# Four chunks of an input projection fed together, and a last pass cut into 640, 320 and 128 columns

### What is the reference?

```python
def mixer(h, conv_hist, pool_hist, pos0, w_in, ...):
    proj = jnp.einsum('btd,de->bte', h, w_in)
    a, gate, xb = proj[..., :C_CONV], proj[..., C_CONV:2 * C_CONV], proj[..., 2 * C_CONV:]
    u = a * jax.nn.sigmoid(gate)
    u_full = jnp.concatenate([conv_hist.astype(u.dtype), u], axis=1)
    c = jax.nn.silu(head_layernorm(depthwise_causal_conv(u_full, w_dw, b_dw), ln_g, ln_b))
    p = multiscale_pool(pool_hist.astype(xb.dtype), xb, pos0, w_pool, pool_scale)
    y = jnp.einsum('bte,ed->btd', jnp.concatenate([c, p], axis=-1), w_out)
...
    xp = xp + mixer(rmsnorm(xp, norm_mix_g[l]), ...)
    xp = xp + sq_relu_mlp(rmsnorm(xp, norm_ffn_g[l]), w_up[l], w_down[l])
...
y_prompt = rmsnorm(xp, final_norm_g)[:, N_META:]
```

### What was edited?

At the start, four chunks (g0, g1, a0, a1) are loaded in quarters, each with four pieces of all four, and each arriving piece of x is multiplied by all four at once, into four banks; the fourth of them joins in the second block at its sixth piece. The 94 columns of the four chunks share one bank. Squares are taken for two pieces at a time, values are scaled by the row factor on their own before they meet the gate, and banks are given by a table. The last columns of x (xs2) are loaded after the fourth piece of the first block. Chunk x7 follows at once, and MAIN's first half is put in another order; the ring's next loads wait for the first R.

At the end, the passes have 640, 320 and 128 columns in place of 576, 384 and 128. The 640 are taken as 128 and then 512, and the last up block computes its first 512 columns last. The 128-column pass has groups of 4, 4, 4, 3 and 1 rows, the last one behind the sums of the first three groups. The scalings of the 320 columns are spread over these groups.

The diff, in its core; most removed lines, which stand in the kernel above, are left out:

```diff
 NG, GF = 4, 16
-CA, CB0, CC0 = (512, 576), (0, 384), (384, 128)
+CA, CB0, CC0 = (448, 640), (0, 320), (320, 128)
+PASS_A = [(960, 128), (448, 512)]
+ROWS_C = [(0, 4), (4, 4), (8, 4), (12, 3), (15, 1)]
 NLATE = 7
-FIRST = [("g", 0), ("a", 0), ("g", 1), ("a", 1), ("g", 2)]
-MAIN = [("x", 7), ("x", 6), ("cv", 0), ("g", 3), ("ln", 0), ("a", 3), ("cv", 1), ("x", 5), ("ln", 1), ("g", 4),
-        ("cv", 2), ("a", 4), ("ln", 2), ("pm", 3), ("x", 4), ("cv", 3), ("g", 5), ("ln", 3), ("a", 5), ("cv", 4), ("pm", 2), ("g", 6),
+def up_blocks(g, f):
+    return (1, 2, 0) if (g, f) == (NG - 1, GF - 1) else (0, 1, 2)
+FIRST = [("g", 0), ("g", 1), ("a", 0), ("a", 1)]
+MAIN = [("x", 6), ("g", 2), ("cv", 0), ("a", 2), ("ln", 0), ("g", 3), ("cv", 1), ("a", 3), ("ln", 1), ("x", 5), ("cv", 2),
+        ("g", 4), ("ln", 2), ("pm", 3), ("a", 4), ("x", 4), ("cv", 3), ("g", 5), ("ln", 3), ("a", 5), ("cv", 4), ("pm", 2), ("g", 6),
         ("ln", 4), ("a", 6), ("cv", 5), ("x", 3), ("ln", 5), ("g", 7), ("cv", 6), ("a", 7), ("ln", 6), ("x", 2), ("x", 1),
         ("cv", 7), ("pm", 1), ("ln", 7), ("x", 0), ("pm", 0)]
-CHUNKS = FIRST + [("a", 2)] + [it for it in MAIN if it[0] in "gax"]
-MIXED = [("a", 2, 0), ("g", 0, 2), ("a", 2, 1), ("a", 0, 2), ("g", 1, 2), ("a", 1, 2), ("g", 2, 2), ("a", 2, 2)]
+CHUNKS = FIRST + [("x", 7)] + [it for it in MAIN if it[0] in "gax"]
 ROW = {"a": 0, "g": CC, "x": 2 * CC}
-GATE_ORDER = [(j, tb) for tb in range(3) for j in range(3)] + [(j, tb) for j in range(3, 8) for tb in range(3)]
+GATE_FIRST = [(0, 0), (0, 2), (0, 1), (1, 0), (1, 2), (1, 1)]
+GATE_ORDER = GATE_FIRST + [(j, tb) for j in range(2, 8) for tb in range(3)]
+JOIN, SUM0, SUM2 = 5, 1, 7
...
                 eng.dma_start(out=XS0[:, 2 * i:2 * i + 2, :], in_=xs0_d[i].rearrange("p (c t) -> p c t", c=2)).then_inc(s_x0[i], 16)
-            eng.wait_ge(s_w[3], 16)
-            eng.dma_start(out=XS2, in_=xs2_d.rearrange("p (c t) -> p c t", c=16)).then_inc(s_x2, 16)
+                if i == 3:
+                    eng.dma_start(out=XS2, in_=xs2_d.rearrange("p (c t) -> p c t", c=16)).then_inc(s_x2, 16)
             for i in range(8):
                 eng.dma_start(out=XS1[:, 2 * i:2 * i + 2, :], in_=xs1_d[i].rearrange("p (c t) -> p c t", c=2)).then_inc(s_x1[i], 16)
...
+            for q in range(4):
+                eng.dma_start(out=WQ[:, :, q, :], in_=wq_d[q].rearrange("p (n e) -> p n e", n=4)).then_inc(s_wq[q], 16)
...
+            eng.wait_ge(s_x1[2], 16)
+            load_w(4)
+            eng.wait_ge(s_x1[6], 16)
             load_w(5)
+            for j in range(3):
+                load_hist(j)
             eng.wait_ge(s_x1[7], 16)
             load_w(6)
+            eng.dma_start(out=WP, in_=wpool_d.rearrange("p (g k d) -> p g k d", g=4, k=2)).then_inc(s_wp, 16)
             load_w(7)
             load_w(8)
+            eng.wait_ge(s_r, 64)
+            n = 0
             for kind, j in MAIN:
                 if kind == "g":
...
+            def sum_pairs(tb):
+                b = begin(("ss", 0, tb))
+                eng.wait_ge(s_acc, ACN[(tb, 7)])
+                eng.matmul(bank(b), onesf, ACCP[tb][:, 0:512], start=True, stop=False)
+                eng.matmul(bank(b), onesf, ACCP[tb][:, 512:1024], start=False, stop=True).then_inc(s_unit, 1)
+            def scaled(tb, c):
+                if c % 2 == 0:
+                    eng.wait_ge(s_hta, 8 * tb + c // 2 + 1)
+                else:
+                    eng.wait_ge(s_htd, HTD[(tb, c // 2)])
             eng.wait_ge(s_const, 6)
             for c in range(16):
+                if c % 4 == 0:
+                    eng.wait_ge(s_wq[c // 4], 16)
+                scaled(0, c)
+                for n, (kind, j) in enumerate(FIRST):
+                    b = begin((kind, j, 0))
+                    ins = eng.matmul(bank(b), W16[n][:, c, :], HT[:, c, 0:512], start=(c == 0), stop=(c == 15))
                     if c == 15:
                         ins.then_inc(s_unit, 1)
+            for c in range(16):
+                scaled(1, c)
+                for n, (kind, j) in enumerate(FIRST):
+                    if n == 3 and c < JOIN:
+                        continue
+                    b = begin((kind, j, 1)) if c == (JOIN if n == 3 else 0) else BANK[(kind, j, 1)]
+                    for k in range(JOIN + 1) if n == 3 and c == JOIN else (c,):
+                        ins = eng.matmul(bank(b), W16[n][:, k, :], HT[:, k, 512:1024], start=(k == 0), stop=(k == 15))
+                    if c == 15:
+                        ins.then_inc(s_unit, 1)
+                if c == SUM0:
+                    sum_pairs(0)
+                if c == SUM2:
+                    b = begin(("ss", 0, 2))
+                    eng.wait_ge(s_acc, ACN[2])
+                    eng.matmul(bank(b, 94), onesf, ACC2, start=True, stop=True).then_inc(s_unit, 1)
+                    b = begin("four")
+                    for n in range(4):
+                        for k in range(16):
+                            ins = eng.matmul(bank(b)[:, 94 * n:94 * n + 94], W16[n][:, k, :], HT[:, k, 1024:NCOL], start=(k == 0),
+                                             stop=(k == 15))
+                    ins.then_inc(s_unit, 1)
+            slot = weights(4)
+            b = begin(("x", 7, 0))
+            for c in range(16):
+                ins = eng.matmul(bank(b), W16[slot][:, c, :], HT[:, c, 0:512], start=(c == 0), stop=(c == 15))
+                if c == 7:
+                    sum_pairs(1)
+            ins.then_inc(s_unit, 1)
+            proj(("x", 7, 1), slot, 1)
+            proj(("x", 7, 2), slot, 2)
...
-                    for tb, (c0, n) in enumerate(TBK):
+                    for tb in up_blocks(g, f):
+                        c0, n = TBK[tb]
                         if g == 0 and f == 0:
...
-                for tb in (1, 2):
-                    c0, n = TBK[tb]
+                for k, (c0, n) in enumerate(PASS_A):
                     if d == 0:
-                        eng.wait_ge(s_at, 48 * (NG - 1) + 48)
-                    b = begin(("da", d, tb))
+                        eng.wait_ge(s_at, 48 * NG - 1 + k)
+                    b = begin(("da", d, k))
                     last_down(bank(b, n), wd, c0, n).then_inc(s_unit, 1)
...
+            c0, n = CC0
+            def rows_c(q):
+                d0, nd = ROWS_C[q]
+                b = begin(("dc", q))
+                for i in range(nd):
+                    ins = last_down(bank(b)[:, n * i:n * i + n], last_block(d0 + i), c0, n)
+                    if q == 0 and i == 2:
+                        last_squares(0, *CB0, ACC_B)
+                ins.then_inc(s_unit, 1)
             for q in range(4):
+                rows_c(q)
             b = begin(("ss", 2, 3))
             eng.wait_ge(s_acc, ACC_C)
             for i in range(4):
+                eng.matmul(bank(b, n), onesf, ACC4[:, n * i:n * i + n], start=(i == 0), stop=False)
+            rows_c(4)
+            eng.wait_ge(s_sq, SQ_LAST[("c", 3)])
+            for i in range(3):
+                eng.matmul(bank(b, n), onesf, SQL[1][:, n * i:n * i + n], start=False, stop=False)
+            eng.wait_ge(s_sq, SQ_LAST[("c", 4)])
+            eng.matmul(bank(b, n), onesf, SQL[0][:, 0:n], start=False, stop=True).then_inc(s_unit, 1)
...
+            for p in range(8):
+                prepare(0, p)
+                if p == 4:
+                    eng.wait_ge(s_x2, 16)
+                    eng.activation(out=SQ2.rearrange("p (c t) -> p c t", c=16), in_=XS2, func=AF.Square).then_inc(s_sq, 1)
+            for p in range(8):
+                prepare(1, p)
+                if p == 1:
+                    rsqrt_row(0, 0)
+                if p == 5:
+                    rsqrt_row(0, 2)
+            rsqrt_row(0, 1)
             tables(SIGM)
+            for j, tb in GATE_FIRST:
+                sigmoid(j, tb)
...
+            for q, (d0, nd) in enumerate(ROWS_C):
                 eng.wait_ge(s_read["dve"], RANK[("dc", q)])
+                src = X1Q[d0 // 4].rearrange("p (d t) -> p d t", d=4)[:, d0 % 4:d0 % 4 + nd, c0:c0 + n]
+                dst = SQL[q % 2][:, 0:n * nd] if q else ACC4
+                last_square("c", q, src, dst.rearrange("p (d t) -> p d t", d=nd))
                 if q == 0:
                     last_rsqrt(0, *CB0)
                 if q < 3:
                     eng.wait_ge(s_sq, SQ_LAST[("c", q)])
+                    times_g(d0, nd)
             last_rsqrt(3, c0, n)
...
+            def prepare(tb, p):
+                src = (XS0, XS1)[tb]
+                eng.wait_ge((s_x0, s_x1)[tb][p], 16)
+                eng.tensor_scalar(out=HT[:, 2 * p + 1, 512 * tb:512 * tb + 512], in0=src[:, 2 * p + 1, :],
+                                  scalar1=GV[:, 0, 2 * p + 1:2 * p + 2], scalar2=None, op0=ALU.mult).then_inc(s_htd, 1)
+                for i in ([p - 1] if p >= 2 else []) + ([7] if p == 7 else []):
+                    add_square(ACCP[tb], SQP[i % 2], SQN[(tb, i)])
...
+            def scale_a(j, tb):
+                c0, n = TB[tb]
```

(139 more changed lines are left out.)

217 lines of the change are left out of this document (57 added, 160 removed).

### What does the profiler show before the change?

How to read it: one execution, slowest core, us unless ns; L and a number is a source line. 1 busy time by engine, 2 the same in 40 slices (tenths; PEclk the granted TensorE clock), 3 DMA queues, 4 the chain that set the end, 5 groups by cost and what they waited for, 6 DMA issues and landing times.

```text
span 1358.5 us, 23403 instructions; the slowest of 8 cores (1353.8 to 1358.5 us)
## 1 busy us (share of the span) xinstructions
PE 1312.1 (97%) x9210; PEld 654.7 (48%) x9210; DVE 448.8 (33%) x805; ACT 320.7 (24%) x598; POOL 118.6 (9%) x211
## 2 busy tenths in 40 slices
PE   3979999999999999999999999999999999999996
PEld 1444455444444444444444444444444444444565
DVE  3664756644332121221212212222122221223375
ACT  4615665643341110000111000012100001111123
POOL 1221121000000000000000000000000000001000
PEclk9999999999999999999999999999999999999998
DMA  8979675587467444444444444443444434447033
GB/s 188 230 149 194 118 151 101 120 228 171 68 106 129 78 65 76 72 69 78 65 76 74 67 78 66 75 74 67 78 66 75 76 65 78 68 73 125 1 140 124
DMA packets 42218, 135.94 MB, mean 100 GB/s; under 512 B 4688, under 2 KB 10960, under 8 KB 41680
## 3 DMA queue, kind: packets, MB, share of 16 engines
q0 software_dynamic: 25488, 89.73, 40.2%
q1 hardware_dynamic: 16624, 44.73, 11.6%
HBM read 201.37 MB, written 12.11 MB: 157 GB/s over the span
## 4 chain that ended last, share of the span: by engine, by line
PE 91%; DMA 2%; DVE 2%; issue 2%; ACT 1%; SPq 0%; POOL 0%; DVEq 0%; ACTq 0%; POOLq 0%
PE psum L567 35%; PE psum L577 26%; PE psum L519 9%; PE psum L431 8%; PE psum L590 8%; PE psum L488 3%; PE psum L465 1%; DMA arena<-arena 1%; DMA arena<-xs 1%; PE psum L512 0%; POOL arena L367 0%; DVE arena L939 0%; SPq L302 0%; PE psum L438 0%; DVE arena L1061 0%
## 5 line engine op out<-in xcount | busy, mean ns | idle before, releaser
L567 PE MATMUL psum<-arena 128*128 128x512 bf16 (+1 forms) x3072 | 472.9, 317 | 0.0
L577 PE MATMUL psum<-arena 128*128 128x512 bf16 (+1 forms) x2304 | 354.4, 317 | 0.0
L567 PEld LDWEIGHTS psum<-arena 128*128 128x128 bf16 x3072 | 230.6, 98 | 242.3 <-issue 1.1
L791 ACT ACTIVATE arena<-arena 128x512 bf16<-128x512 f32 (+1 forms) x192 | 90.0, 499 | 733.1 <-DVE arena L1044 733.1
L577 PEld LDWEIGHTS psum<-arena 128*128 128x128 bf16 x2304 | 172.9, 98 | 181.3
L1044 DVE SCALAR_TENSOR_TENSOR arena<-psum,arena 128x512 f32<-128x512 f32 (+1 forms) x192 | 96.9, 532 | 374.5 <-PE psum L567 369.4
L1018 DVE TENSOR_TENSOR arena<-psum,arena 128x512 f32<-128x512 f32 (+1 forms) x192 | 98.0, 533 | 340.5 <-PE psum L577 281.1
L431 PE MATMUL psum<-arena 128*128 128x512 bf16 (+1 forms) x1056 | 167.0, 318 | 2.8 <-DVE arena L896 2.1
L431 PEld LDWEIGHTS psum<-arena 128*128 128x128 bf16 x1056 | 83.2, 98 | 85.3 <-issue 7.5
L590 PE MATMUL psum<-arena 128*128 128x64 bf16 (+3 forms) x1024 | 119.1, 279 | 1.5 <-ACT arena L791 1.5
L519 PE MATMUL psum<-arena 128*128 128x512 bf16 (+1 forms) x768 | 118.3, 317 | 0.4 <-DVE arena L914 0.4
(11 more groups left out here) (70 smaller groups left out, 481.3 us busy)
## 6 DMA issues: line engine op xcount, KB each, us to landing
arena<-w_up POOLq DMA_DIRECT2D x64, 512.0 KB, 5.2
arena<-w_down POOLq DMA_DIRECT2D x64, 512.0 KB, 5.2
arena<-arena SPq DMA_DIRECT2D x32, 400.0 KB, 7.9
arena<-w_in POOLq DMA_DIRECT2D x24, 512.0 KB, 9.9
arena<-xs SPq DMA_DIRECT2D x16, 512.0 KB, 12.2
arena<-w_out POOLq DMA_DIRECT2D x16, 512.0 KB, 7.8
arena<-xr SPq DMA_DIRECT2D x3, 2176.0 KB, 25.2
y<-arena SPq DMA_DIRECT2D x8, 576.0 KB, 3.0
```

Source lines behind the costliest of these rows:

```text
L567: ins = eng.matmul(bank(b, n), W16[slot][:, c, :], H2T[:, c, c0:c0 + n], start=(c == 0), stop=(c == 15))
L577: ins = eng.matmul(bank(b, n), W16[slot][:, f, :], AT[:, f, c0:c0 + n], start=(f == 0), stop=(f == 15))
L791: eng.activation(out=AT[:, f, c0:c0 + n], in_=RR[k % 3][:, 0:n], func=AF.Square).then_inc(s_at, 1)
```

### How fast was the old version?

| what | value |
|---|---|
| median of 3 runs | 1360.02 us (1358.18 to 1360.2) |
| profiled execution, own time | 1359.52 us |
| its span on the slowest core | 1358.5 us (cores 1353.8 to 1358.5) |
| granted TensorE clock, all cores | 0.992 to 0.994 |
| TensorE busy | 1312.1 us, 97% of the span |
| VectorE, ScalarE, GpSimd busy | 448.8, 320.7, 118.6 us |
| chain that ended last | PE 91%, DMA 2%, DVE 2%, issue 2%, ACT 1% |

### Did it help?

The edit cost 0.95% of the run time.

The changed kernel takes 1373.04 us (1372.27 to 1374.8 in the undisturbed runs) against 1359.92: a ratio of 1.0095, 95% interval 1.0082 to 1.0108, about 13 us slower. In some executions one die's cores run slower for a while, whatever the kernel; all comparisons here leave those out. The profiled execution took 1372.94 us, with a span of 1371.9 us on its slowest core.

The account below looks back on a forecast made before the run. TensorE was taken to bound the kernel except in its first 100 us (transfers) and last 15 us (VectorE and ScalarE finishing the norm). Gains of 17 + 5 + 4 = 26 us gave 1334 us, between 1322 and 1348.

Parts of the forecast that it names:

- 17 us saved in the opening: Opening: first convolution starts about 25 us earlier, but with seven chunks done in place of eight, 7.6 us less work.
- The step that failed in the opening: Opening: bytes sum to 43 us, 50 with contention; statistics and sigmoids 9 us, R 15.5 more, to about 75 us.
- The middle's term: Middle: TensorE stops 133.9 to 143.0 us behind VectorE's pooling of two x chunks; half of 9 us back, 5.
- The end's term: Last groups and final sum: earlier, narrower scalings and short last sum give 3 us, first 128 columns up to 1; together 4.
- The way to the other side: Opening and middle: quartered weights hold x back, products end near 75 us, plus 8 us stalls; about 1365 us; slower 0.05.
- new stops of 8 us in the middle: Middle, within the way to the other side: VectorE's extra separate scalings bring new stalls of some 8 us.

### Why was the prediction wrong?

The forecast was 1334 us, 26 us faster; measured is 13 us slower. It was the sum of three terms: 17 us saved in the opening (TensorE's first convolution was to start at 75 us with seven chunks done; before, it started at 100 with eight), 5 in the middle, 4 at the end. The end came as forecast, the other two did not: behind the first convolution the changed kernel is about level with the one before, and from there to the output projection it loses 17 us.

**The main cause is transfers that meet, in two places and with about the same loss in each.** With the second half of x held back until the first weights were in, the kernel took 1362.4 us in place of 1372.9; with five of the later weight loads issued ahead, 1361.5; with both, 1352.7, less than the kernel before.

**The first place is the start, with the weights and the second half of x side by side.** The four first chunks' weights come in quarters on GpSimd's queue while SyncE asks for both halves of x without a wait in between. Both queues are served together: from 3 to 45 us x has 65% of the transfer engines' time and the weights 39% (the shares are rough and exceed 100% in sum). So the quarters land at 17.9, 27.1, 36.0 and 44.8 us, and the last products of the first block, which need the last quarter, end at 50.1. Everything that TensorE does next stands behind that. With the second half of x held back until the last quarter was in, the quarter landed at 33.5 us, those products ended at 40.0, and the kernel was 10.6 us faster.

**The step that failed in the opening** was to add up all bytes (43 us of transfers, 50 with contention) and to let the statistics and the first gate follow 9 us after the last byte. The sum of the transfers was right: the last piece of x landed at 49.9 us. But products do not end with the last byte. The order of arrival decides how much work is left then: half of the products, 17 us at the full clock, and most of the second half's scaling still lay behind the last quarter of weights. The first U (a gate joined to its value; R, which the convolution reads, is made of its copies) was ready at 79.3 us and not at 59, and the first convolution started at 94.6 and not at 75. Freeing ScalarE and VectorE, which stood still from about 34 to 53 us because the first block's statistics came earlier in their programs, scaled six of the eight pieces by 44 us and gained only 2.6 us: TensorE had the next block's 17 us of products to do from 50.6 us on in any case. Late weights are not all of the missed 20 us: with x held back the four chunks' products still ended at 60.1 us, 20 us after those of the first block, and the first convolution started at 84.4. What would win back the rest was not tried.

The lower clock has a part in it. In this stretch TensorE has products for 5 us, then waits for a quarter, and the granted clock falls to half, the lower of its two levels (0.50 from 35 to 40 us). The 64 products of the first block keep it busy for 22.1 us; with the second half of x held back, for 17.3. The larger part of this is hidden behind the waits for weights: the last 16 products took 5.30 us (0.68 granted) where 16 such products take 3.61 at the full clock, 1.7 us on the way to the second block. The Trainium skill, page "TensorE: Matmul & The Clock Gate", section "What's actually happening", says that the gate follows how busy TensorE has been; the rows agree, with half the clock in the stop-and-go stretch and the full clock (1.00) from 50 to 94 us, when TensorE is busy for 85 to 100% of each 5 us. (The 1.00 in the row from 10 to 20 us does not fit: the products that start there follow each other at 0.43 us, as they do from 36 to 41, where 0.50 is granted.)

**The middle's term was a misreading.** The prediction took 9 us between two TensorE pieces of the chain of waits (133.9 to 143.0 us) for a stop behind VectorE's pooling, and half of it for a gain. The timeline of the same kernel before shows TensorE at work there:

```profile
135.29 7.07 PE L431 MATMUL psum<-arena 128*128 128x512 bf16 x32
142.97 0.83 PE L431 MATMUL psum<-arena 128*128 128x94 bf16 x16 [0.61 <-DVE arena L961]
```

The real stop was 0.6 us. The chain follows whatever released the next piece, here VectorE's queue, and says nothing of what TensorE did meanwhile. There were no 5 us to be had. Nor did the change space the poolings in the opening: in the changed kernel two run nearly back to back from 84.8 to 103.5 us.

**The second place is what the prediction left out:** how far ahead the later weights are asked for, chunk by chunk into a ring of nine buffers. Before, GpSimd issued six ring loads beyond the first nine before it entered the loop over the chunks; after, none. A ring load then stands in its program behind the wait for a later gate's sigmoids. Near the end of the projection GpSimd waits 29 us and then issues seven loads in 4.5 us, and these meet the last copies of R: from the first request to the last landing they take 20.3 us (251.2 to 271.5), where before they were in by the time that TensorE came to them, 15 us after the request (242.3 to 257.3). TensorE stops 5.5 us and does the convolution at the lower clock in 6.6 us instead of 4.0 (granted clock 0.60 in that stretch, 1.00 before the change); the third convolution has a smaller such stop of 2.7 us. Issuing five loads ahead, with nothing else altered, took away both stops, and the kernel took 1361.5 us, 11.4 less. With the second half of x held back as well it took 1352.7, 7 to 9 us below the kernel before (ratio 0.9937, 0.9914 to 0.9959). The two causes are separate, and together they are more than the whole loss.

**The end's term was right.** Passes of 640, 320 and 128 columns, with the last row by itself and the scalings spread, gained 3.7 us by the two traces and 2.9 us when put alone on the kernel before (1357.1 us; 4 was forecast). The parts are where they were looked for: TensorE's idle time ahead of the final sum fell from 5.2 to 1.6 us, and that at the start of the last passes from 1.5 to 1.0.

**The way to the other side** that the prediction named came near: it had x held back by the weights until the first chunks' products ended near 75 us; they ended at 70.2. But it blamed the short stretches in which a quarter is written, and the experiments say otherwise: the weights cost 7.1 us of the transfer engines per MB with either order. It was the weights that x held back. It also expected new stops of 8 us in the middle, and put them on VectorE's separate scalings. There are 11.8 us of new stops, 3.5 behind ScalarE and 8.3 behind the copies of R, the latter from the order of the loads.

What stays open: with both edits TensorE is 7.6 us ahead by work when the first convolution starts and only 3.2 us ahead at the output projection. A stop of 3.5 us stands in between, with a chunk behind it that takes 9.4 us in place of 7.7 at a lower clock. There a layer norm waits for ScalarE, which has a gate's sigmoids in front of it, and this gate waits for VectorE's two poolings (82 to 103 us with the change alone). That the poolings cause it was read from the trace and not tried.

### What carries over to other kernels?

Adding up bytes gives the time of the last one; what the next engine can do earlier depends on which arrives first. What is needed first should not share the transfer engines with what is needed later: a wait that holds the later load back can be worth more than asking early. When loads are put in another place of an engine's program, look at which waits now stand in front of them, and how far ahead of their use they go out, to the end of the ring's life and not only where the edit is. A gap between two of an engine's pieces in the chain of waits is not idle time; the engine's own timeline tells.

### What did the runs show of the hardware?

The forecast named it as a danger that the quarters move slowly because they are written in shorter stretches: 1 KB at a time in place of 4 KB. With x beside them they took 7.1 us of the 16 transfer engines per MB written. With the second half of x held back they were alone from 28 to 33 us (95.7% for 0.71 MB), and that makes 6.7 us per MB; whole chunks alone, before the change (24 to 35 us: 81.8% for 1.39 MB), took 6.5. The difference is some 4%, far less than what sharing with x cost: the last quarter landed at 44.6 us with the second half of x beside it, and at 33.5 without.
